# Second norm's sums by a tile of ones, its inverse root taken at full width, and the bias tables and merge gates swap their places in SBUF

### What does this kernel compute?

```python
h = x + 0.5 * mod[:, 0, 2][:, None] * swiglu(modulate(x, gn[0], ...), lw['w_ffn1_gu'], lw['w_ffn1_down'])
u = modulate(h, gn[1], mod[:, 1, 0], mod[:, 1, 1])      # RMS norm over 1024 features, gain, scale, shift
q, kc, ks, kw, gn, ch, cb, cc, mg = split(u @ w_in)     # kc, ks, kw: three sets of keys and values
kv_c = compress_kv(concat(gather(cache_c), kc), pe_cmp, w_cmp1, w_cmp2)   # w1 is w_cmp1
# attention over compressed, selected and window keys, with biases from a table of relative positions
# conv branch; h += gate * ((sig(gA) * A + sig(gB) * Bc) @ w_out); second feed-forward network; final norm
```

### Which lines change?

The second norm no longer makes column sums, a diagonal of inverse roots and a spread: four matmuls with the 128 x 128 tile of ones as the weights put the sums of squares on every partition at once. ScalarE takes the square root from PSUM in two halves of 258 columns (the mean and epsilon by `scale` and `bias`), and VectorE takes the reciprocal of each half, in place in `rinv`. The low part of the first key weight comes after the first three normalised tiles and not ahead of them. The first norm stays as it was. The second half of `w1` is loaded at unit 25 of the down projection and is used first. The bias tables and the merge gates swap places, so that most tables are fetched ahead of `prompt_layer`.

```diff
+                elif u == W1_UNIT:                                   # SyncE, down projection, unit 25
+                    e.dma_start(w1[:, 1, :, :], d["w1"][:, 1]).then_inc(w1_second_in, 16)
...
             e.dma_start(w1[:, 0, :, :], d["w1"][:, 0]).then_inc(w1_first_in, 16)
-            e.dma_start(w1[:, 1, :, :], d["w1"][:, 1]).then_inc(comp_in, 16)
...
-            for j in range(2):                                       # GpSimd
-                kv_store(j)
-            e.wait_ge(prep_ready, 1)
+            kv_store(0)
             e.wait_ge(bias_out, 16)
...
+            e.dma_start(bnew[:, :], bass.AP(tensor=fd, offset=PAST, ap=[[LF, NH], [1, SQ], [1, SQ]])
+                        ).then_inc(table_in, 16)
+            kv_store(1)
+            e.wait_ge(prep_ready, 1)
             e.dma_start(bsel[:, :], ...
...
+                else:                                                # ScalarE, norm(1)
+                    e.wait_ge(eps_ready, 1)
+                    for a in range(2):
+                        e.wait_ge(ssum_ready, 2 + a)
+                        e.activation(rinv[:, HT * a:HT * a + HT], out2(RINV_SLOT[1])[:, a, :], ACT.Sqrt, scale=1.0 / D,
+                                     bias=root5[:, 5:6]).then_inc(root_ready, 1)
...
+                if n:                                                # VectorE, norm(1)
+                    for a in range(2):
+                        e.wait_ge(root_ready, 2 + a)
+                        ins = e.reciprocal(rinv[:, HT * a:HT * a + HT], rinv[:, HT * a:HT * a + HT])
+                    chain(ins)
+                else:
+                    inv_root()
+                for k in range(KD if n == 0 else 3):
+                    scaled(k)
                 if n:
                     late_lo(0)
-                for k in range(KD if n == 0 else 3):
-                    scaled(k)
...
+            def second_sums():                                       # TensorE
+                o = out2(RINV_SLOT[1])
+                e.wait_ge(ssq_ready, 13)
+                e.wait_ge(h_ready, KD)
+                for a in range(2):
+                    mm(o[:, a, :], ones[:, :], ssq[:, HT * a:HT * a + HT], start=True, stop=False)
+                e.wait_ge(sq_last, 2)
+                for a in range(2):
+                    mm(o[:, a, :], ones[:, :], rinv[:, HT * a:HT * a + HT], start=False, stop=True
+                       ).then_inc(ssum_ready, 1)
...
             ada_sum(G_NORM)
-            norm_sum(1)
+            second_sums()
             ada_turn(G_NORM)
-            norm_spread(1)
...
             def cached_layer():
                 e.wait_ge(ch_in, 16 * NPG)
-                e.wait_ge(ms_ready, 2)
-                for c in range(2):
+                e.wait_ge(w1_second_in, 16 + 16)
+                for c in (1, 0):
```

More of the change, by code:

```diff
@@ L69 @@
 ADA_RING = 8
+W1_UNIT = 25
 ADA_GROUPS = [(0, 512), (2048, 512), (7168, 512)] + [(4096 + 1024 * i, 256) for i in range(3)]
@@ L354, in build @@
         w1_end = o_mix[0]
-        bp = place(o_bias, "bp", [P, GQ, 512])
-        bpc = place(o_bias, "bpc", [P, GQ, NCP])
-        bmask = place(o_bias, "bmask", [P, 512 + NCP])
+        bsel_start = o_bias[0]
         bsel = place(o_bias, "bsel", [NH * SQ, PAST])
-        bnew = place(o_bias, "bnew", [NH * SQ, SQ])
+        sgB = place(o_bias, "sgB", [NR, 1024])
+        sgA = place(o_bias, "sgA", [NR, 1024])
+        stok = place(o_bias, "stok", [NO, 2, 256])
         assert o_bias[0] <= w1_end
@@ L422, in build @@
         vw = place(o_set, "vw", [P, 4, P])
-        sgB = place(o_set, "sgB", [NR, 1024])
-        sgA = place(o_set, "sgA", [NR, 1024])
-        stok = place(o_set, "stok", [NO, 2, 256])
+        table_start = o_set[0]
+        bp = place(o_set, "bp", [P, GQ, 512])
+        bpc = place(o_set, "bpc", [P, GQ, NCP])
+        bmask = place(o_set, "bmask", [P, 512 + NCP])
+        bnew = place(o_set, "bnew", [NH * SQ, SQ])
         assert o_set[0] <= 3 * SET
@@ L459, in build @@
         raw_h_lo = at("raw_h_lo", o_ch, [P, 2, 1024], F32R)
-        raw_b = at("raw_b", bias_start, [P, 4, 1024])
-        raw_b_lo = at("raw_b_lo", bias_start, [P, 4, 1024], F32R)
+        raw_b = at("raw_b", table_start, [P, 3, 1024])
+        raw_b_lo = at("raw_b_lo", table_start, [P, 3, 1024], F32R)
+        raw_s = at("raw_s", bsel_start, [P, 1, 1024])
+        raw_s_lo = at("raw_s_lo", bsel_start, [P, 1, 1024], F32R)
+        assert 2 * KF * NO * 4 <= table_start and table_start + 3 * 4096 <= 3 * SET
         acc_of = [at("acc_n", o_norm[0], [P, NMOD, 4 * 256]), at("acc_s", o_S, [P, NMOD, 4 * 256])]
@@ L465, in build @@
         raw_v_lo = at("raw_v_lo", 7 * SET, [P, 2, 1024], F32R)
-        assert bias_start + 4 * 4096 <= o_norm[0]
         assert max(ends) <= nc.sbuf_usable_end
@@ L480, in build @@
         ADA_BANK = (7, 6, 7, 6, 7, 5)
-        SUM_BANK = (0, 4)
+        SUM_BANK = 0
         RINV_SLOT = (1, 1)
@@ L573, in landing @@
             for first, n, places in ((0, 4, (raw_l, raw_l_lo)), (4, 2, (raw_e, raw_e_lo)), (11, 2, (raw_h, raw_h_lo)),
-                                     (13, 4, (raw_b, raw_b_lo)), (17, 2, (raw_v, raw_v_lo))):
+                                     (13, 3, (raw_b, raw_b_lo)), (16, 1, (raw_s, raw_s_lo)), (17, 2, (raw_v, raw_v_lo))):
                 if first <= x < first + n:
@@ L633, in build @@
         psum_free, silu_ready, hid_hi, hid_lo = sem("psum_free"), sem("silu_ready"), sem("hid_hi"), sem("hid_lo")
-        w1_first_in = bias_in
+        w1_first_in, w1_second_in = bias_in, vec_in
+        eps_ready = sem("eps_ready")
         land_in = [sem(f"land_in{i}") for i in range(8)] + ada_first_in + x_in + [cond_in]
@@ L761, in _ @@
             e.memset(ones[:, :], 1.0)
+            e.memset(root5[:, 5:6], EPS).then_inc(eps_ready, 1)
             def sum_squares(n):
@@ L844, in _ @@
                         ).then_inc(table_in, 16)
-            e.dma_start(bnew[:, :], bass.AP(tensor=fd, offset=PAST, ap=[[LF, NH], [1, SQ], [1, SQ]])
-                        ).then_inc(table_in, 16)
             e.wait_ge(l_used, N_KV)
@@ L850, in _ @@
             e.memset(qs[:, :, :], 0.0).then_inc(zeroed, 1)
-            e.wait_ge(diag_ready, 4)
+            e.wait_ge(root_ready, 3)
             e.dma_start(root5[:, :], d["convT"].rearrange("p k t -> p (k t)")).then_inc(conv_in, 16)
@@ L931, in norm @@
                     e.activation(rinv[:, :], h[:, KD - 1, :], ACT.Square).then_inc(sq_last, 1)
-                e.wait_ge(ms_ready, n + 1)
-                e.activation(root5[:, 0:5], root5[:, 0:5], ACT.Sqrt).then_inc(root_ready, 1)
+                if n == 0:
+                    e.wait_ge(ms_ready, 1)
+                    e.activation(root5[:, 0:5], root5[:, 0:5], ACT.Sqrt).then_inc(root_ready, 1)
+                else:
[4 more added lines that the diff above has]
+                                     bias=root5[:, 5:6]).then_inc(root_ready, 1)
                 if n == 0:
@@ L1315, in late_lo, with inv_root @@
                                 ).then_inc(l_lo, 1)
-            def inv_root(n):
-                e.wait_ge(ssum_ready, n + 1)
-                e.tensor_scalar(root5[:, 0:5], PS[:, SUM_BANK[n], 0:5], 1.0 / D, EPS, ALU.mult, ALU.add
+            def inv_root():
+                e.wait_ge(ssum_ready, 1)
+                e.tensor_scalar(root5[:, 0:5], PS[:, SUM_BANK, 0:5], 1.0 / D, EPS, ALU.mult, ALU.add
                                 ).then_inc(ms_ready, 1)
-                e.wait_ge(root_ready, n + 1)
+                e.wait_ge(root_ready, 1)
                 e.reciprocal(root5[:, 0:5], root5[:, 0:5]).then_inc(rinv_ready, 1)
-                e.wait_ge(rinv_ready, n + 1)
+                e.wait_ge(rinv_ready, 1)
                 e.tensor_tensor(rinv[:, 0:3 * P].rearrange("p (t q) -> p t q", t=3),
@@ L1331, in norm @@
             def norm(n):
-                spread = out2(RINV_SLOT[n])
+                spread = halves(rinv[:, :]) if n else out2(RINV_SLOT[n])
                 def scaled(k):
-                    if k == 0:
-                        e.wait_ge(spread_ready, 2 * n + 1)
+                    if n:
+                        e.tensor_tensor(halves(normed(n, k)), halves(h[:, k, :]), spread, ALU.mult).then_inc(nt_ready, 1)
+                    elif k == 0:
+                        e.wait_ge(spread_ready, 1)
                         e.tensor_tensor(normed(n, k)[:, 0:HT], h[:, k, 0:HT], spread[:, 0, :], ALU.mult)
-                        e.wait_ge(spread_ready, 2 * n + 2)
+                        e.wait_ge(spread_ready, 2)
                         e.tensor_tensor(normed(n, k)[:, HT:T], h[:, k, HT:T], spread[:, 1, :], ALU.mult
@@ L1342, in scaled @@
                         e.tensor_tensor(halves(normed(n, k)), halves(h[:, k, :]), spread, ALU.mult).then_inc(nt_ready, 1)
-                inv_root(n)
+                if n:
+                    for a in range(2):
[6 more added lines that the diff above has]
+                    scaled(k)
                 if n:
```

(35 more changed lines are left out.)

### What did one profiled run look like?

The page is one execution under the profiler, slowest core; times in us unless marked ns, Lnnn a source line. Parts: engine busy times, 40 slices in busy tenths (PEclk is TensorE's granted clock), DMA queues, the critical chain, the costliest instruction groups (busy, mean ns, idle before and its releaser), DMA issues.

```text
span 703.1 us, 12435 instructions; the slowest of 8 cores (694.1 to 703.1 us)
## 1 busy us (share of the span) xinstructions
PE 667.0 (95%) x4889; PEld 550.8 (78%) x4889; DVE 540.1 (77%) x873; ACT 357.8 (51%) x591; POOL 91.8 (13%) x106
## 2 busy tenths in 40 slices
PE   3879999999999999999999999999898899999996
PEld 0359988888899999999999998998445666666654
DVE  1457987777788999858878788654898679899985
ACT  1146555444455666722112214542667866777772
POOL 4234000000000000002312221663032000000000
PEclk9989999999999999999999998999999999999999
DMA  8974277777623323286776525558987579999990
GB/s 231 335 249 120 73 257 251 257 242 248 215 79 122 134 77 120 70 261 214 222 232 225 179 98 175 162 137 204 284 262 207 179 227 330 340 306 339 328 311 19
DMA packets 39106, 146.29 MB, mean 208 GB/s; under 512 B 5375, under 2 KB 6015, under 8 KB 35448
## 3 DMA queue, kind: packets, MB, share of 16 engines
q1 hardware_dynamic: 36592, 140.07, 61.1%
q0 software_dynamic: 1936, 4.89, 3.1%
q10 hardware_dynamic: 520, 0.53, 0.3%
HBM read 144.93 MB, written 1.07 MB: 208 GB/s over the span
## 4 chain that ended last, share of the span: by engine, by line
PE 77%; DVE 9%; DMA 7%; issue 2%; ACT 2%; SPq 2%; DVEq 0%; ACTq 0%
PE PS L2001 28%; PE PS L1952 16%; PE PS L2246 6%; PE PS L2248 6%; PE PS L2247 6%; PE PS L2102 5%; DMA raw<-in_w_gu 5%; PE PS L1901 2%; PE PS L1968 2%; DVE acc_s L1279 2%; DMA raw<-in_w_dn 1%; PE PS L2136 1%; DMA raw<-in_w_late 1%; DVE raw_lo L1314 1%; SPq L675 1%
## 5 line engine op out<-in xcount | busy, mean ns | idle before, releaser
L2001 PE MATMUL PS<-X,wh 128*128 128x258 f32 x1120 | 204.5, 284 | 0.2 <-DVE wl L1385 0.2
L2001 PEld LDWEIGHTS PS<-X,wh 128*128 128x128 f32 x1120 | 173.2, 189 | 13.0 <-issue 7.9
L2001 PE MATMUL PS<-X,wl 128*128 128x258 f32 x560 | 158.2, 283 | 0.0
L2001 PEld LDWEIGHTS PS<-X,wl 128*128 128x128 f32 x560 | 105.7, 189 | 0.0
L906 ACT ACTIVATE wh<-raw 128x640 fp32r<-128x640 f32 (+2 forms) x34 | 27.7, 815 | 112.8 <-PE PS L1952 88.6
L1952 PE MATMUL PS<-hl,wh 128*128 128x258 f32 x352 | 71.1, 283 | 0.0
L1385 DVE TENSOR_TENSOR wl<-S,wh 128x512 fp32r<-128x512 f32 x80 | 55.0, 687 | 15.3 <-ACT wh L976 14.7
L976 ACT ACTIVATE wh<-S 128x512 fp32r<-128x512 f32 x80 | 50.3, 629 | 30.0 <-DVE S L1403 17.4
L1296 DVE TENSOR_TENSOR wl<-raw,wh 128x768 fp32r<-128x768 f32 (+2 forms) x35 | 32.8, 938 | 29.4 <-ACT wh L906 29.3
L1952 PEld LDWEIGHTS PS<-hl,wh 128*128 128x128 f32 x352 | 54.6, 190 | 0.0
L1952 PE MATMUL PS<-X,wh 128*128 128x258 f32 x272 | 52.7, 284 | 0.3 <-DVE wl L1296 0.3
(11 more groups left out here) (560 smaller groups left out, 1458.8 us busy)
## 6 DMA issues: line engine op xcount, KB each, us to landing
ada<-in_w_ada SPq DMA_DIRECT2D x24, 1024.0 KB, 7.6
raw<-in_w_gu SPq DMA_DIRECT2D x44, 512.0 KB, 5.1
raw_l<-in_w_late SPq DMA_DIRECT2D x32, 512.0 KB, 9.3
raw<-in_w_late SPq DMA_DIRECT2D x31, 512.0 KB, 7.0
ada_l<-in_w_ada SPq DMA_DIRECT2D x24, 512.0 KB, 4.8
raw_e<-in_w_late SPq DMA_DIRECT2D x16, 512.0 KB, 11.3
raw_h<-in_w_late SPq DMA_DIRECT2D x14, 512.0 KB, 10.4
raw_b<-in_w_late SPq DMA_DIRECT2D x14, 512.0 KB, 12.0
```

The costliest lines, as they stand in the source:

```text
L2001: ins = mm(triple(i, PASS_BANK[j]), w[:, k, :], X[:, s, which, k, :], start=(j in (A11, A12, S1) and k == 0 and w is wh_ and which == 0), ...
```

### What were the times without the change?

| | |
|---|---|
| time, median of 3 runs | 703.83 us (702.93 to 704.23) |
| the profiled execution's own time | 705.03 us |
| its span on the slowest core (core 0) | 703.1 us |
| spans of the 8 cores | 694.1 to 703.1 us |
| mean granted TensorE clock, cores | 0.986 to 0.993 |
| busy on core 0: TensorE, VectorE, ScalarE, GpSimd | 667.0, 540.1, 357.8, 91.8 us |
| share of TensorE in the chain that ended last | 77% |
| HBM read | 144.93 MB, 208 GB/s over the span |

### Faster or slower?

Change in run time: +0.25%.

The changed kernel took 706.33 us (median of 20 executions), the kernel before 704.25 us beside it. The ratio is 1.0025, 95% interval 1.0014 to 1.0035: slower by a quarter of a per cent, where 700.6 us was forecast. Ratios leave out executions in which the cores of one die ran at a lower clock than those of the other.

A forecast was written before the change was run, and what follows sets the result against it. The prediction took VectorE's chain of tiles to pace the first key unit, with TensorE's progress releasing later stages: 3.4 us gained, 0.2 taken off, 703.83 - 3.2 = 700.6 us, range 698.0 to 703.0.

The forecast's parts named there:

- TensorE's queue: Second norm: sums, wait and spread go, about 2.4 us off the cached blocks' 9.30; first key unit reached over 5 us earlier.
- The reciprocals: Second norm on VectorE: 258 columns cost about 1.75 us, both halves 3.5, from near 430.3 to near 433.8 us.
- The norm's products, ScalarE's modulation and the low parts keep their times: Second norm's chain: reciprocals end where the old spread ended, so the last low part stays at 445.2 to 446 us.
- Most of it should reach the end: After the key units: TensorE's progress releases later stages, so 3.2 of 3.4 us gained reach the end; tables' loads add nothing.
- The strongest way to no gain: Down projection: early w1 megabyte holds up its weights, low clock in first key unit; 705.3 us; slower given chance 0.06.

### Why was the prediction wrong?

The prediction summed TensorE's queue, then VectorE's chain, arrived at 3.4 us won in the key units and let nearly all of it reach the end: 700.6 us. The measured ratio is 1.0025 (1.0014 to 1.0035), 706.33 us. The main cause: the new norm lets GpSimd start its gathers of cached rows 3.3 us later (18.9 us after the down projection, 15.7 before, means of eight cores). Loads behind them in its queue then travel beside the weights of the attention stage: its last bias table landed 73.3 us after the down projection and not 63.1. The weight loads issued 58 to 70 us after it took 10.2 us to land instead of 7.4, and ScalarE, which splits them, waits 6.9 us for them and not 3.6. Holding the gathers back in the kernel before, and nothing else, gave a ratio of 1.0025 (0.9996 to 1.0054) and moved VectorE's first copy of the conv branch (the conv turn, 175.5 us ahead of the last norm's sums) from 92.3 to 95.1 us after the down projection, nearly as far as the whole change does (95.3). With the new norm alone the ratio was 1.0023 (0.9999 to 1.0046), with the swapped and reordered tables alone 1.0010 (0.9982 to 1.0037). Three of these intervals include no change; the mean span of the eight cores parts them: 2.1 us longer with the gathers held back, 2.7 with the new norm alone, 0.5 with the tables alone, with standard errors of 0.3 and, for the kernel before, 0.15.

**TensorE's queue: right.** Said: the narrow sums, the wait and the spread go, the clock holds, and TensorE is over 5 us early at the first key unit. Measured: 12.7 us after the down projection instead of 17.8 on the cores of the two pages, and 12.7 instead of 17.1 in the mean of the eight; the first layer of the cached blocks' compression took 7.40 us for 9.30. On six of the other seven cores it had taken 8.1 to 8.9 us before, so 5 us is more than most cores gained.

**The reciprocals: right.** Said: 3.5 us for both halves, from 5 and 68 columns. Measured: 3.39 us.

**"The norm's products, ScalarE's modulation and the low parts keep their times": wrong, by 2.9 us.** The last low part ended 21.3 us after the down projection and not 18.3 (on the cores of the two pages; 21.2 and 18.1 in the mean of the eight), for two reasons that the prediction didn't see. ScalarE's load of the square root's table, 1.28 us, ran while it waited for the mean before; now it stands behind the wait for TensorE's sums, and the reciprocals start 4.6 us after the down projection where 3.4 was forecast. And the products read `h` and `rinv`, both in SBUF, where the spread used to be read from PSUM: of GpSimd's four-column steps the first took 2.21 us instead of 0.35, and ScalarE waited 1.58 us for it. It ended only when VectorE was through with two products and the low part of the first key weight (1.22 us), which the change had moved there and for which the prediction had put some tenths. With a square root of one column in front, and the reciprocals written to PSUM, the first two steps took 0.34 us each and the key units ended 3.1 us earlier than in the kernel before, close to the 3.4 forecast. Without that they ended 0.4 us earlier.

On GpSimd's steps the Trainium skill, "SBUF — State Buffer", section "SBUF: two separate sides", says that VectorE and GpSimd share one pair of ports as an exclusive lock, which a VectorE operation with two SBUF inputs takes against a GpSimd operation that reads SBUF. The trace agrees: a step took 0.34 to 0.35 us beside products that read PSUM, 0.72 beside a low part (both inputs in SBUF), in both kernels, and 2.21 where three VectorE operations with two SBUF inputs followed each other without a gap.

**"Most of it should reach the end", with the tables' loads bringing nothing: wrong, and this set the sign.** The prediction took TensorE's progress for what releases the later stages, had the tables' loads move with their readers, and never asked beside what GpSimd's loads run. They had slack: in the changed kernel no other engine waited for them up to the conv turn. The weights beside them had none. With 1.3 MB of the tables moved ahead of the gathers the waits for weights fell from 6.9 to 4.4 us, the conv turn from 95.3 to 93.1, and the ratio to the kernel before was 0.9977 (0.9952 to 1.0001). And TensorE, starved, showed a mean granted clock of 0.57 and 0.58 in two windows of 4 us on core 1, where it was 1.00 before.

**The strongest way to no gain: wrong in its mechanism.** It blamed the early megabyte of w1 and a low clock in the first key unit. The down projection's end stood at 423.9 us in both kernels (means of eight cores), and the clock was 1.00 in the windows of the first key unit.

That the change cost through the crowded transfers is shown by the delayed gathers and by the tables moved ahead. How much of it is the transfers' time and how much the low clock after them no run measured apart. An estimate from the two traces, means of eight cores: of the 3.4 us lost between the key units' end and the conv turn, 2.1 are idle time of TensorE, so about 1.3 are slower work, with the clock at its lower level for 6.0 us instead of 2.1. What in GpSimd's queue slows the weight loads stays open: with the gathers held back it moved 0.72 MB in the 20 us from 60 us after the down projection on, in the changed kernel 0.39, for about the same loss.

### What carries over to other kernels?

When a chain gets longer, list what stands behind it in the queue of each engine in it, transfers above all, and look at which traffic they meet when they start later: a load with slack of its own can still push one that has none. When a tile moves from PSUM to SBUF, look for small GpSimd operations beside its readers. When an activation function's input comes later or in another way, see whether its table load still lies in front of the wait.

### What did the runs show of the hardware?

- A reciprocal of 128 x 258 took 1.70 us on VectorE (3.39 for two), close to the 1.75 of the slope from 5 and 68 columns (0.19 and 0.58 us, 6.2 ns a column); a product of 128 x 516 took 0.69.
- GpSimd's work on 128 x 4 took 0.34 us beside VectorE products that read PSUM, 0.72 beside a single operation with two SBUF inputs (0.69), 1.25 beside a longer one (1.22), and 2.21 beside three of them in a row.
- ScalarE's load of the square root's table took 1.28 us. In the kernel before, where one wait stands ahead of the square root, it ran before that wait was over; in the changed kernel, where two do, it ran behind the second.
- GpSimd's queue of transfers can stand still with all its semaphores met: 8.58 us behind the last store of keys in the changed kernel, 7.38 us ahead of the load of `root` in the kernel before (both core 1), in each case behind the four bp loads and the mask. GpSimd executed nothing meanwhile. What limits the queue wasn't tried. On core 1 of the changed kernel:

```profile
481.25 0.57 POOL L828 DMA_DIRECT2D out_kvT<-kT  x1
490.41 0.55 POOL L829 DMA_DIRECT2D out_kvT<-vT  x1 [8.58 <-issue]
```

- With the DMA engines' share at 0.89 to 0.95, only 145 to 192 GB/s came through while bp and the mask were under way (476 to 488 us in windows of 4 us, core 1 of the changed kernel), against 354 GB/s at a share of 1.01 from 492 to 496. A busy share says little of the bytes.
